# A third token tile summed on TensorE in the tail of a decoder layer

## The edit

Tile 2 joins tile 3 in `SUM_TILES`. TensorE adds its `x_rows` and both weighted read-back rows in PSUM; VectorE's `combine(2)` and `add_fold(2)` go. By the code that depends on `SUM_TILES`, ScalarE squares tile 2 from PSUM in two halves, VectorE adds the two partial sums, makes two more weight diagonals during the first expert turn, and finishes tile 2 from PSUM in two halves.

```diff
-SUM_TILES, FOLD = (3,), 2
+SUM_TILES, FOLD = (2, 3), 2
...
             pe.wait_ge(fold_ready, 1)
             fold_rows(0, 0)
             fold_rows(1, 0)
+            sum_rows(2, (0,))
             fold_rows(2, 0)
             fold_rows(0, 1, end=True)
             fold_rows(1, 1, end=True)
+            sum_rows(2, (1, 2))
             fold_rows(2, 1, end=True)
             sum_rows(3, (0, 1, 2))
             fold_rows(3, 0)
...
             combine(1)
             add_fold(0)
-            combine(2)
             add_fold(1)
-            add_fold(2)
             dve.wait_ge(gain_in, 48)
```

## The program it belongs to

```python
    e_w = jax.nn.softmax(e_val, axis=-1) * g_w          # two expert weights per token
    ...
        y = y + jnp.einsum('bsef,efd->bsd', act, w_down[g]).astype(f32)
...
        x = x + hierarchical_moe(rms_norm(x, ln2_g[l]), ...)
    return rms_norm(x, final_norm_g)                    # per token: x * rsqrt(mean(x*x) + eps) * g
```

## Where the time went without the edit

| | us |
|---|---|
| median of 3 runs | 497.31 (496.69 to 499.49) |
| the profiled execution, its own time | 495.97 |
| its span | 494.2 |
| PE busy | 473.5 (96%) |
| DVE busy | 343.2 (69%) |
| ACT busy | 277.6 (56%) |

### One profiled run, no edit

How to read it: one execution, slowest core, us unless ns; L and a number is a source line. 1 busy time by engine, 2 the same in 40 slices (tenths; PEclk the granted TensorE clock), 3 DMA queues, 4 the chain that set the end, 5 groups by cost and what they waited for, 6 DMA issues and landing times.

```text
span 494.2 us, 7372 instructions
## 1 busy us (share of the span) xinstructions
PE 473.5 (96%) x2366; PEld 358.1 (72%) x2366; DVE 343.2 (69%) x734; ACT 277.6 (56%) x548; POOL 95.3 (19%) x141
## 2 busy tenths in 40 slices
PE   7799999999999999999999998999999999999992
PEld 7776676767777777776787885777677777777761
DVE  3848484847575754656753667798798698699796
ACT  4624545454536366865730345486877677587633
POOL 3020000000000000010200000526645554554200
PEclk9999999999999999999999998999999999999997
DMA  8059221212121211720000669697999999973354
GB/s 296 25 182 366 64 77 40 73 47 70 51 62 62 56 69 44 292 91 1 2 0 1 255 231 379 203 321 225 422 423 423 423 384 384 365 296 151 145 221 170
DMA packets 18388, 91.34 MB, mean 185 GB/s; under 512 B 6593, under 2 KB 6721, under 8 KB 13568
## 3 DMA queue, kind: packets, MB, share of 16 engines
q1 hardware_dynamic: 13552, 83.47, 45.2%
q0 software_dynamic: 4816, 7.61, 4.4%
HBM read 89.23 MB, written 15.73 MB: 212 GB/s over the span
## 4 chain that ended last, share of the span: by engine, by line
PE 73%; DVE 10%; DMA 9%; ACT 3%; issue 3%; SPq 1%; DVEq 0%; POOL 0%; ACTq 0%
PE bank L561 24%; DMA set<-w_expert 6%; PE bank L826 4%; PE bank L587 3%; PE bank L685 3%; PE bank L833 3%; PE bank L831 3%; PE bank L832 3%; PE bank L687 3%; PE bank L686 3%; PE bank L598 3%; PE bank L608 3%; PE bank L854 2%; PE bank L858 2%; PE bank L856 2%
## 5 line engine op out<-in xcount | busy, mean ns | idle before, releaser
L982 ACT ACTIVATE attn<-attn,neg_max 128x128 f32<-128x128 f32 (+3 forms) x48 | 26.6, 558 | 53.9 <-DVE neg_max L1294 53.9
L561 PE MATMUL bank<-hT_high,w_qv_high 128*128 128x512 f32 x128 | 52.1, 407 | 1.1 <-DVE hT_low L1261 0.6
L561 PE MATMUL bank<-hT_low,w_qv_high 128*128 128x512 f32 x128 | 50.2, 392 | 0.0
L561 PE MATMUL bank<-hT_high,w_qv_low 128*128 128x512 f32 x128 | 49.9, 390 | 0.0
L1583 DVE TENSOR_TENSOR set_low<-set,gu_high 128x1024 fp32r<-128x1024 f32 x36 | 42.7, 1219 | 3.7 <-ACT gu_high L1132 3.5
L1132 ACT ACTIVATE gu_high<-set 128x1024 fp32r<-128x1024 f32 x36 | 36.6, 1055 | 7.8 <-DMA set<-w_expert 3.8
L478 POOL TENSOR_SCALAR_AFFINE_SELECT wide<-wide 128x128 f32<-128x128 f32 x8 | 4.0, 518 | 184.4 <-ACT wide L1053 184.4
L831 PE MATMUL bank<-gu_high,xT_high 128*128 128x512 f32 x96 | 38.8, 404 | 0.0
L832 PE MATMUL bank<-gu_high,xT_low 128*128 128x512 f32 x96 | 37.4, 390 | 0.0
L1294 DVE CUSTOM_DVE_ANT_0 attn<-bank,attn 128x128 f32<-128x128 f32 (+3 forms) x48 | 21.9, 488 | 16.2 <-issue 15.6
L1363 DVE SCALAR_TENSOR_TENSOR x_rows<-bank,mix_root,x_rows 128x512 f32<-128x512 f32 x24 | 17.9, 749 | 18.2 <-PE bank L687 18.0
(11 more groups left out here) (274 smaller groups left out, 1208.5 us busy)
## 6 DMA issues: line engine op xcount, KB each, us to landing
set<-w_expert SPq DMA_DIRECT2D x12, 2048.0 KB, 27.3
w_raw<-w_qkv SPq DMA_DIRECT2D x24, 512.0 KB, 3.6
set<-w_expert SPq DMA_DIRECT2D x12, 1024.0 KB, 28.3
attn<-w_expert SPq DMA_DIRECT2D x4, 2048.0 KB, 27.3
mixer_w<-w_out SPq DMA_DIRECT2D x1, 4096.0 KB, 14.5
attn<-w_expert SPq DMA_DIRECT2D x4, 1024.0 KB, 22.1
set<-y_dram SPq DMA_DIRECT2D x4, 1024.0 KB, 8.5
x_rows<-x SPq DMA_DIRECT2D x4, 512.0 KB, 5.8
```

Of the source, the lines that this page charges most:

```text
L561: mm = pe.matmul(dst[:, :], w_split[w][of_w][:, c, :], hT[of_h][:, c, :], start=(c + k == 0), stop=(c == KC - 1 and k == 2))
L982: act.activation(prob[:, u % 4, 0:w], prob[:, u % 4, 0:w], ACT.Exp, bias=neg_max[:, u:u + 1], scale=-1.0, accum_out=den[:, u:u + 1]).then_ ...
```

## Expected

The prediction took TensorE's added sum matmuls ahead of the last square to bound the tail: 490.3 + 0.1 + 4.32 + 0.35 = 495.1 us against 491.18, 3.9 us later. 497.3 + 3.9 = 501.2 us, range 499.8 to 502.6 us.

## Measured

Change in run time: +0.65%.

| | before | after |
|---|---|---|
| median, 17 runs each (us) | 496.71 (493.4 to 500.21) | 499.13 (497.74 to 503.5) |
| span of the profiled execution (us) | 494.2 | 496.5 |
| PE, DVE, ACT busy (us) | 473.5, 343.2, 277.6 | 476.6, 341.8, 278.4 |

The ratio is 1.0065, with a 95% interval of 1.0041 to 1.0089: slower by 3.2 us (0.0065 x 496.71), between 2.0 and 4.4 us. The ratio is worked out from all the runs and is not the quotient of the two medians, which is 1.0049, or 2.4 us, and lies inside the interval.

A forecast was written before the change was run, and what follows sets the result against it.

The forecast's parts named there:

- VectorE's chain in the tail hid a TensorE path only 0.98 us shorter: Last 25 us: waits run on VectorE, TensorE hardly behind; 0.98 us between last square and last roots is all the slack.
- the relief would bring tiles 0 and 1 out 2 us earlier and help nobody: Tail: 3.84 us removed from VectorE; tiles 0 and 1 about 2 us earlier, last pair still waiting for the fourth tile's fold.
- six more sum matmuls would add 4.8 us, less the 0.44 us wait for the fourth tile's rows: TensorE in the tail: 4.8 us of added sum matmuls, with no idle time except 0.44 us, which is swallowed.
- the last square was forecast 4.4 us later: Tail: last fold and so last square come 4.4 us later, at 490.3 us instead of 485.88.
- VectorE's last part would grow by 0.35 us: VectorE after the last square: a small add of halves, 0.2 us, and a third tile finished in halves, 1.40 against 1.25.
- The sum of 3.9 us: End of the tail: last finish ends at 495.1 us against 491.18, 3.9 us later, with the stores behind it unchanged.
- The time of 501.2 us: Whole kernel: 497.3 + 3.9 = 501.2 us, range 499.8 to 502.6 us.
- The chance of 0.88 for slower by over 0.5%: Whole kernel: chances faster by over 0.5% 0.03, within 0.5% 0.09, slower by over 0.5% 0.88.
- with the added matmuls half as long TensorE would stay within its slack: Tail, strongest way to the other side: VectorE's 3.84 us would count, less 0.35 us; about 496.5 us; no chance of its own.
- Two more diagonals in the expert stretch, mostly hidden: Expert stretch, ahead of the tail: two more diagonals cost VectorE some tenths of a us, mostly hidden.

## Afterwards

### Why the prediction was right

The main cause: the change puts six fp32 sum matmuls, 5.15 us, in series on TensorE ahead of the last square (the sum of squares of tile 3, without which the last roots can't start), where TensorE had no idle time but a wait of 0.44 us for rows from memory, and the 3.84 us that it takes from VectorE could bring no more than the 0.98 us that lay between the end of the last square and VectorE's start on the last roots. The tail, from the start of the first fold matmul to the end of the span, grew from 22.46 to 26.38 us. With the six matmuls alone taken out of the changed kernel, it fell to 22.15 us; with the two through the identity alone taken out it fell by 1.74 us, their own time. These are tails of one trace each; the time of the whole kernel is too wide to show them (without the six matmuls its ratio to the kernel before was 0.9973 to 1.0063, and that of the changed kernel 1.0041 to 1.0089).

Point by point:

- **That VectorE's chain in the tail hid a TensorE path only 0.98 us shorter.** Right. With VectorE's combine and add of tile 2 alone taken out of the kernel before, the tail lost 0.63 us of the 3.84 us, and VectorE then waited 1.91 us for the last square. The rest of the 0.98 us went mostly to a longer wait of TensorE for the rows from memory, 0.73 us in that execution instead of 0.44.
- **That the relief would bring tiles 0 and 1 out 2 us earlier and help nobody.** Right. Counted from the first fold matmul, VectorE begins to scale them 10.59 us in instead of 12.72. With the old VectorE work put back beside the new TensorE work, the tail was 26.44 us against 26.38. After the change VectorE waits 5.63 us for the last square.
- **That six more sum matmuls would add 4.8 us, less the 0.44 us wait for the fourth tile's rows.** Slightly small at both ends. They took 5.15 us (0.86 us for one, twelve records in all). The difference in start times that gave 4.8 us was taken to the record of the first fold matmul behind them, which starts 0.46 us behind the last row of the sums, not 0.86 us. What was swallowed was also more than the wait shown. That wait is counted from the end of the last fold record, but in an unbroken stream the next record starts 0.16 us before that end; and tile 3's six sums take 4.82 us to the start of the next fold with the wait ahead of them, and 4.74 us without it. So the stall of before comes to 0.44 + 0.16 + 0.08 = 0.68 us. 5.15 - 0.68 = 4.47 us; the last square was forecast 4.4 us later and came 4.52 us later, so the two errors nearly cancelled.
- **That VectorE's last part would grow by 0.35 us, by one small add and a third tile finished in halves from PSUM.** Right: 4.65 us instead of 4.32, of which 0.20 us is the added sum of halves and 0.13 us the finish in halves.
- **The sum of 3.9 us.** The tail grew by 3.92 us. The whole kernel, over 17 runs each, grew by 3.2 us (2.0 to 4.4 us), which holds it.
- **The time of 501.2 us, range 499.8 to 502.6 us.** The 3.9 us were put on a median of 497.3 us from three runs, while the kernel before had a median of 496.71 us over 17 runs. The measured ratio on that base of three runs gives 497.31 x 1.0065 = 500.5 us, inside the range; the plain median of after, 499.13 us, is 0.7 us under its lower end. Of the 2.1 us between 501.2 and 499.13, 0.6 us is the base, and the rest is growth: 3.9 us were forecast, the ratio gives 3.2 and the two medians 2.4. The mechanism held and the size came out on the low side. The chance of 0.88 for slower by over 0.5% was rather high for an effect of this size: the interval of 0.41% to 0.89% reaches under 0.5%.
- **That with the added matmuls half as long TensorE would stay within its slack, and the time would be about 496.5 us.** This way to the other side does not add up by its own numbers. Half of 4.8 us, less the 0.44 us, is 2.0 us, and 1.0 us more than the slack; with the 0.35 us at the end the kernel would still be 1.3 us slower. The added matmuls would have to cost less than about 1.4 us to stay within the slack. They took 5.15 us, so the case did not arise.
- **Two more diagonals in the expert stretch, mostly hidden.** They are made near 330 us, at 0.28 us each and started 0.2 us apart, and no engine is shown as waiting for them directly. Whether they cost anything ahead of the tail stays open. From 325 to 470 us TensorE waited 0.4 us for VectorE's `actT_low` once in the kernel before and in that without VectorE's work on tile 2, which make two diagonals, and two or three times in the four kernels that make four; that the diagonals do it was not tested. The executions come to the tail at 470.1 to 474.4 us, in no order that follows the diagonals. The wait of TensorE for expert weights near 350 us differs more: none in the changed kernel, 0.47 us in the kernel before, and 2.96 us in the changed kernel without its six added matmuls, which came last to its tail.

### What to carry to other kernels

Before work is moved off the engine that the chain of waits names, look at the engine that would be next: the gain ends at its slack (here 0.98 us), and if the work moves onto that engine, what it costs beyond the slack makes the kernel slower. Compare the prices too: the sum through weights and PSUM costs TensorE 5.15 us in fp32 for a tile, for which VectorE needs 3.84 us, so between two engines that end within 1 us of each other, as here, the trade loses. And where an effect is smaller than the spread of a whole execution, measure it from an event that both traces have: the changed kernel and that without its six added matmuls had the same span of 496.5 us with tails of 26.38 and 22.15 us. Then look at where the two came apart ahead of that event: here that was at a wait for expert weights, long before the change acts.

### What the runs showed of the hardware

- One 128x512 matmul of the program on plain fp32 operands takes 0.86 us of TensorE (5.15 us for six), one on rounded operands (the fold) 0.23 us (1.84 us for eight), at a granted clock of 1.00, the 2.4 GHz level, in both. These rows of the windows view of the changed kernel (window, its length, then PE busy, PEld, DVE, ACT, POOL, granted clock, DMA share, GB/s) are the stretch of tile 3's sums and that of its fold:

```profile
480.90:485.50 4.60, 4.60 (x13) 1.97 (x12) 2.29 (x2) 0.88 (x4) 0.00 (x0) 1.00 0.56 228
485.52:488.00 2.48, 2.43 (x10) 1.48 (x8) 0.00 (x0) 0.48 (x1) 0.00 (x0) 1.00 0.00 0
```

The Trainium skill, "TensorE: Matmul & The Clock Gate", section "Back-to-back issue gap", gives N/2.4 + 2.5 ns for one matmul by itself at full clock, about 216 ns for 512 columns, and about 131 ns for each in a stream of weight loads and matmuls. The fold is such a stream, and this case's trace does not agree with the second figure: it shows 230 ns for each, near the first. The plain fp32 form took 858 ns, 3.7 times as long as the rounded one.
- A wait that is shown as 0.44 us held TensorE up by 0.68 us. 0.16 us of the difference is the overlap of two matmul records in an unbroken stream, and 0.08 us the longer first record behind the wait (1.10 us for the first two, 1.02 us without a wait). In the chain the same six sums show as 5.39 us behind a wait and 5.15 us in a stream; 0.16 us of that is only where the chain makes its cut.
- The four reads of 1 MB each that bring the expert rows back, issued within 1.4 us, took from 4.8 us to 12.0 us from issue to landing in the kernel before, and from 4.8 to 11.8 us in the changed one. They took from 4.8 to 12.3 us in the changed kernel without tile 2's sums; there TensorE reaches tile 3's rows before they have landed, and the last read stands in the chain.
